# Upper copies of the 32x32 inverse blocks from a transposing VectorE instruction, and level 0 of the inverse on VectorE alone, in a two-layer hybrid decoder step

## The chip, the cores and the metric

The kernel runs on one core of a Trainium2 chip. The metric is the device time of one execution in microseconds (us). Before the change it is 1939.68 us, the median of three runs.

## What is computed

One inference step of a trunk of two layers, over 256 prompt tokens and 8 sample tokens (264 columns in all), everything in float32. Each layer makes one wide input projection of the normed input, feeds four branches with it (retention, gated DeltaNet, a short convolution, pooling), projects each branch back to the model width, merges the four with sigmoid gates and adds an output projection. The change concerns the gated DeltaNet branch, which is computed in chunks, and in each chunk needs the solution of a unit lower triangular system:

```
L = where(strict, einsum('bhnid,bhnjd->bhnij', kb, kc) * decay, 0.0)
A = L + eye(C)
rhs = concatenate([vc * bc[..., None], kb * exp(b)[..., None]], axis=-1)
sol = triangular_solve(A, rhs, left_side=True, lower=True, unit_diagonal=True)
u, w = sol[..., :dv], sol[..., dv:]
...
v_new = u - einsum('bhcd,bhde->bhce', w_n, s)
o = einsum('bhcd,bhde->bhce', qd_n, s) + einsum('bhij,bhje->bhie', attn_n, v_new)
s = s * dl_n[..., None, None] + einsum('bhcd,bhce->bhde', kd_n, v_new)
```

The kernel uses chunks of 128 tokens: 4 heads by 2 chunks give 8 matrices of 128x128 per layer, whose inverses it forms explicitly.

## The kernel before

**The weight stream.** All large products go through one stream of units of 128x512 weights, 4 blocks of 128x128 each. SyncE loads a unit into one of 4 slots of `raw` (L391) once the slot's unit before has been split. ScalarE rounds it to `whi` (L616), VectorE makes the rest `wlo` (L985), and TensorE multiplies, for each block, whi by hi, whi by lo and wlo by hi (L1595 to L1597, 12 matmuls of 264 columns a unit). TensorE waits for `lo_ready` ahead of each unit, ScalarE for `unit_used` before it overwrites a slot of `whi`, SyncE for `lo_ready` before it reloads a slot of `raw`. A unit is split three units ahead of its use: the helper `units(a, b)` does on ScalarE and VectorE `split(j + 3, j + 4)` where TensorE multiplies unit j. In the merge stage, in which the change lies, five units form a product of the gates and one of a branch, and after every fifth VectorE also multiplies the two and adds (`merge_block`, L1367 to L1371).

**The inverse.** It is worked into the merge stage: between the units 14 to 41 of the stage, in seven levels v of four units each (`LEVU`). `E_` holds the 8 matrices, transposed (its upper triangle is used). `TR` holds the inverses of all 32 diagonal blocks of 32x32 (4 per matrix, one on each group of 32 partitions): columns 0 to 7 of it the lower copies, columns 8 to 15 the transposed, upper copies. `packed` is the identity in that layout. Levels 0 to 4 (`SMALL`) double the size of the inverted blocks inside 32x32 from 1 to 32, in this form:

1. the X pass on TensorE (L1836): 32 products of 32x32, E times the lower copy, into bank side[0]; then two units;
2. VectorE multiplies the result by the level's mask into `Xs` (L1465) once `gX_mm` says that the pass is done;
3. the D pass on TensorE (L1864, L1868): 32 products upper copy times Xs, for the lower copies, and 32 products Xs times upper copy, for the upper copies, into the two halves of bank side[1]; then two units;
4. VectorE subtracts both halves from `TR` in one instruction of 128x512 (L1481) and counts `gTR_ready`, on which TensorE waits ahead of the next X pass.

In level 0 `packed` stands in the place of `TR`. A float32 product shows as two records in the trace, so a pass of 32 products has 64. Levels 5 and 6 put the blocks together to 64 and 128 in the tiles `TL` and `TU`, for which GpSimd copies the diagonal blocks (L578, L581) after level 4.

**The order of the work** is the program order on each engine, written out by hand. Ahead of level 0 VectorE makes the last products of `E_` and the attention scores (L1394, L1400), scales the queries (L1458), and splits two units. In level 0 TensorE also makes the first products of the sample tokens (`sample_rows(0)`, L1766) behind the X pass.

In the trace all tiles from the shared memory (`E_`, `TR`, `Xs`) bear the name `share`, and the banks side[0] to side[3] the name `side`.

## Time and profile before

| | us |
|---|---|
| median of 3 runs | 1939.68 |
| lowest, highest | 1937.73, 1941.73 |
| profiled execution, first to last instruction (span) | 1936.7 |
| TensorE (PE) busy in the span | 1907.4 |
| VectorE (DVE) busy | 1306.5 |
| ScalarE (ACT) busy | 1054.5 |
| GpSimd (POOL) busy | 148.4 |

For the profiled execution only its span is listed; what lies around the span in a timed run is not. The busy times of the engines lie beside each other, so they do not add up to the span. The seven levels lie at 399.5 to 457.4 us of the span for the first layer and at 1350.6 to 1409.6 us for the second.

### The profile page before, as it was taken

The numbers are of one execution on the slowest core, as the hardware profiler recorded it, in microseconds if no ns is written. First come the engines' busy times: TensorE is split into PE (matmuls) and PEld (weight loads), VectorE is DVE, ScalarE is ACT, GpSimd is POOL, SyncE is SP. The second block draws the span as 40 slices with busy tenths as digits, with TensorE's granted clock in tenths as the row PEclk, the third lists the DMA queues.
The fourth block names the chain that finished last, engine by engine and source line by source line (L and its number), as shares of the span: only waits on it lengthen the run. The fifth ranks groups of instructions, "written<-read, shape, count | busy, mean of one in ns | idle before, by whom it ended". The sixth has DMA issues, their size and how long they took to land.

```text
span 1936.7 us, 49691 instructions
## 1 busy us (share of the span) xinstructions
PE 1907.4 (98%) x17624; PEld 1880.7 (97%) x17624; DVE 1306.5 (67%) x2462; ACT 1054.5 (54%) x1970; POOL 148.4 (8%) x270
## 2 busy tenths in 40 slices
PE   9999999999999999999999999999999999999996
PEld 8999999999999999999999999999999999999996
DVE  7887677655665665666688776676565665666666
ACT  6556566544555554545555565664356555545554
POOL 1121110001000000000011111110100000000000
PEclk9999999999999999999999999999999999999998
DMA  7655766546666656565656656755566666666664
GB/s 240 186 161 176 215 199 194 181 133 180 192 208 181 189 173 184 178 184 178 182 179 182 174 174 211 220 175 166 152 193 184 209 190 177 178 182 180 178 184 159
DMA packets 186476, 356.49 MB, mean 184 GB/s; under 512 B 21136, under 2 KB 21616, under 8 KB 186320
## 3 DMA queue, kind: packets, MB, share of 16 engines
q1 hardware_dynamic: 178128, 326.03, 56.2%
q0 software_dynamic: 8192, 28.26, 4.7%
q8 instruction: 113, 1.85, 0.4%
q14 instruction: 43, 0.35, 0.1%
HBM read 341.58 MB, written 12.62 MB: 183 GB/s over the span
## 4 chain that ended last, share of the span: by engine, by line
PE 89%; DVE 4%; ACT 3%; DMA 2%; issue 1%; SPq 0%; DVEq 0%; ACTq 0%
PE acc L1595 28%; PE acc L1596 28%; PE acc L1597 27%; DMA raw<-w_stream 2%; DVE wlo L985 2%; ACT whi L616 1%; DVE wide L1008 1%; DVE share L1066 0%; PE side L1656 0%; PE side L1836 0%; PE side L1864 0%; DMA x<-x_in 0%; PE side L1868 0%; ACT act_hi L621 0%; DVE share L1328 0%
## 5 line engine op out<-in xcount | busy, mean ns | idle before, releaser
L985 DVE TENSOR_TENSOR wlo<-raw,whi 128x512 fp32r<-128x512 f32 x1219 | 832.5, 695 | 481.4 <-ACT whi L616 472.9
L616 ACT ACTIVATE whi<-raw 128x512 fp32r<-128x512 f32 x1219 | 754.9, 629 | 643.8 <-PE acc L1597 507.9
L1595 PE MATMUL acc<-act_hi,whi 128*128 128x264 f32 x3328 | 961.5, 289 | 5.3 <-DVE wlo L985 4.1
L1597 PE MATMUL acc<-act_hi,wlo 128*128 128x264 f32 x3328 | 943.5, 284 | 0.0
L1596 PE MATMUL acc<-act_lo,whi 128*128 128x264 f32 x3328 | 943.1, 283 | 0.0
L1595 PEld LDWEIGHTS acc<-act_hi,whi 128*128 128x128 f32 x3328 | 627.3, 188 | 13.9 <-DVE wlo L985 8.9
L1596 PEld LDWEIGHTS acc<-act_lo,whi 128*128 128x128 f32 x3328 | 628.1, 189 | 0.8
L1597 PEld LDWEIGHTS acc<-act_hi,wlo 128*128 128x128 f32 x3328 | 625.0, 188 | 0.0
L1595 PE MATMUL acc<-y_hi,whi 128*128 128x264 f32 x1536 | 439.5, 286 | 1.1 <-DVE wlo L985 1.0
L1596 PE MATMUL acc<-y_lo,whi 128*128 128x264 f32 x1536 | 435.9, 284 | 0.0
L1597 PE MATMUL acc<-y_hi,wlo 128*128 128x264 f32 x1536 | 434.9, 283 | 0.0
L1595 PEld LDWEIGHTS acc<-y_hi,whi 128*128 128x128 f32 x1536 | 289.4, 188 | 3.3 <-issue 2.8
L1596 PEld LDWEIGHTS acc<-y_lo,whi 128*128 128x128 f32 x1536 | 289.6, 189 | 0.3
L1597 PEld LDWEIGHTS acc<-y_hi,wlo 128*128 128x128 f32 x1536 | 288.4, 188 | 0.0
L1369 DVE TENSOR_TENSOR share<-share,acc 128x264 f32<-128x264 f32 x96 | 41.2, 429 | 18.1 <-ACT share L844 10.4
L1371 DVE TENSOR_TENSOR wide<-wide,share 128x264 f32<-128x264 f32 (+1 forms) x96 | 41.6, 433 | 6.2 <-DVE share L1369 2.4
L626 ACT ACTIVATE share<-x 128x264 f32 x32 | 13.6, 425 | 49.8 <-DVEq L1578 49.8
L1066 DVE SCALAR_TENSOR_TENSOR share<-share,par 128x288 f32<-128x288 f32 x72 | 37.4, 519 | 2.0 <-DVE share L1060 1.1
L844 ACT ACTIVATE share<-acc 128x264 f32<-128x264 f32 x96 | 36.2, 377 | 0.2
L992 DVE TENSOR_TENSOR osq<-osq,share 128x264 f32<-128x264 f32 x32 | 13.9, 433 | 23.6 <-ACT share L626 23.6
L1177 DVE RECIPROCAL share<-share 128x264 f32<-128x264 f32 x16 | 28.8, 1797 | 0.0
L558 POOL DMA_DIRECT2D drow_out<-drow x8 | 4.2, 527 | 317.1 <-ACT drow L854 317.1
(290 smaller groups left out, 1112.1 us busy)
## 6 DMA issues: line engine op xcount, KB each, us to landing
raw<-w_stream SPq DMA_DIRECT2D x1220, 256.0 KB, 2.8
state<-ret_in POOLq DMA_DIRECT2D x8, 512.0 KB, 5.5
share<-vrow_out POOLq DMA_DIRECT2D x8, 512.0 KB, 5.9
s_ret<-state POOLq DMA_DIRECT2D x8, 512.0 KB, 4.6
state<-gdn_in POOLq DMA_DIRECT2D x8, 512.0 KB, 5.4
share<-drow_out POOLq DMA_DIRECT2D x8, 512.0 KB, 4.9
s_gdn<-state POOLq DMA_DIRECT2D x8, 512.0 KB, 4.8
x<-x_in SPq DMA_DIRECT2D x4, 528.0 KB, 6.7
```

The source lines that it names most:

```text
L616: sc.activation(whi[:, s, :], raw[:, s, :], ACT.Copy).then_inc(hi_ready, 1)
L844: sc.activation(msig[:, p, :], acc[2 * p][:, 0:N], ACT.Sigmoid).then_inc(bank_free[2 * p], 1)
L985: ve.tensor_tensor(wlo[:, s, :], raw[:, s, :], whi[:, s, :].bitcast(F32), ALU.subtract).then_inc(lo_ready, 1)
L992: ve.tensor_tensor(sq_sum[:, :], sq_sum[:, :], squares[:, buf, :], ALU.add).then_inc(sq_added, 1)
L1008: return ve.scalar_tensor_tensor(out=tile_of(wide, k), in0=tile_of(x, k), scalar=col(par, Q_NG + n * KT + k), in1=rstd[:, :], op0=ALU.mult ...
L1066: ve.scalar_tensor_tensor(out=gconv[:, j, :], in0=gext[:, j, k:k + GC], scalar=col(par, Q_GCW + (it * 3 + j) * GW + k), in1=gconv[:, j, :] ...
L1177: ve.reciprocal(rn2[:, j, :], rn2[:, j, :]).then_inc(grn_step, 1)
L1369: ve.tensor_tensor(mprod[:, p, :], msig[:, p, :], acc[2 * p + 1][:, 0:N], ALU.mult).then_inc(bank_free[2 * p + 1], 1)
L1371: ve.tensor_tensor(dst, dst, mprod[:, p, :], ALU.add).then_inc(merged_ready, 1)
L1595: mm(acc[bank][:, 0:N], w_h, hi[:, k0 + k, :], start=first and k == 0, stop=False)
L1596: mm(acc[bank][:, 0:N], w_h, lo[:, k0 + k, :], start=False, stop=False)
L1597: op = mm(acc[bank][:, 0:N], w_l, hi[:, k0 + k, :], start=False, stop=last and k == UK - 1)
```

## The change

Three things. First, the D passes of levels 1 to 4 make the lower copies alone, 32 products in place of 64. VectorE subtracts half as much (128x256), counts a new semaphore `glower_ready`, waits for it itself, and makes the upper copies from the lower ones with one transposing instruction, which transposes each 32x32 block in place of its own; this one counts `gTR_ready`. TensorE waits for `glower_ready` ahead of an X pass, and for `gTR_ready` ahead of a D pass.

Second, level 0 has no products. With the identity for `TR`, its result is the identity minus the first off-diagonal entry of each pair, so VectorE makes it from `E_`: four multiplications of 32 partitions each by a new constant (minus one at the pairs, `C_UP`), one addition of `packed`, and one transposing instruction from the upper to the lower copies, with waits on its own semaphores (`gfirst_step`, `glower_ready`) between them.

Third, the counts of `gX_mm`, `gX_ready` and `gD_mm` go by six levels in place of seven (`PLEVELS`). Levels 5 and 6 keep their instructions.

```diff
 LEVELS = 7
+PLEVELS = LEVELS - 1
 LEVU = 4
...
 C_MASK = C_PACK + QUAD
-C_DM = C_MASK + SMALL * QUAD
+C_UP = C_MASK + SMALL * QUAD
+C_DM = C_UP + QUAD
...
+        gfirst_step, glower_ready = sem("gfirst_step"), sem("glower_ready")
...
+                lower, upper = TR[:, 0:HC, :], TR[:, HC:2 * HC, :]
                 for v in range(LEVELS):
                     at = LEV0 + v * LEVU
-                    if v < SMALL:
-                        dve.wait_ge(gX_mm, l * LEVELS + v + 1)
+                    if v == 0:
+                        for q in range(0, P, QUAD):
+                            step = con[q:q + QUAD, C_UP:C_UP + QUAD].rearrange("p (c j) -> p c j", c=1)
+                            last = ve.tensor_tensor(upper[q:q + QUAD], E_[q:q + QUAD, :, q:q + QUAD],
+                                                    step.to_broadcast([QUAD, HC, QUAD]), ALU.mult)
+                        last.then_inc(gfirst_step, 1)
+                        dve.wait_ge(gfirst_step, l * 2 + 1)
+                        ve.tensor_tensor(upper, upper, packed.rearrange("p (c j) -> p c j", c=1).to_broadcast([P, HC, QUAD]),
+                                         ALU.add).then_inc(gfirst_step, 1)
+                        dve.wait_ge(gfirst_step, l * 2 + 2)
+                        ve.transpose(lower.rearrange("p c j -> p (c j)"), upper.rearrange("p c j -> p (c j)")).then_inc(glower_ready, 1)
+                        dve.wait_ge(glower_ready, l * SMALL + 1)
+                        dve.sem_inc(gTR_ready, 1)
+                    elif v < SMALL:
+                        dve.wait_ge(gX_mm, l * PLEVELS + v)
                         mask = con[:, C_MASK + QUAD * v:C_MASK + QUAD * (v + 1)]
                         ve.tensor_tensor(Xs[:, :, 0:QUAD], side[0][:, 0:HC * QUAD].rearrange("p (c j) -> p c j", c=HC),
                                          mask.rearrange("p (c j) -> p c j", c=1).to_broadcast([P, HC, QUAD]),
...
-                    dve.wait_ge(gD_mm, l * LEVELS + v + 1)
-                    if v < SMALL:
-                        old = TR[:, :, :]
-                        if v == 0:
-                            old = packed.rearrange("p (c j) -> p c j", c=1).to_broadcast([P, 2 * HC, QUAD])
-                        ve.tensor_tensor(TR[:, :, :], old, side[1][:, :].rearrange("p (c j) -> p c j", c=2 * HC),
-                                         ALU.subtract).then_inc(gTR_ready, 1)
+                    if v:
+                        dve.wait_ge(gD_mm, l * PLEVELS + v)
+                    if 0 < v < SMALL:
+                        ve.tensor_tensor(lower, lower, side[1][:, 0:HC * QUAD].rearrange("p (c j) -> p c j", c=HC),
+                                         ALU.subtract).then_inc(glower_ready, 1)
+                        dve.wait_ge(glower_ready, l * SMALL + v + 1)
+                        ve.transpose(upper.rearrange("p c j -> p (c j)"), lower.rearrange("p c j -> p (c j)")).then_inc(gTR_ready, 1)
...
                 for v in range(LEVELS):
                     at = LEV0 + v * LEVU
-                    if v:
+                    if 0 < v < SMALL:
+                        pe.wait_ge(glower_ready, l * SMALL + v)
+                        for c, q in quads():
+                            op = mm(side[0][q:q + QUAD, c * QUAD:(c + 1) * QUAD], E_[q:q + QUAD, c, q:q + QUAD],
+                                    TR[q:q + QUAD, c, :], start=True, stop=True, tile_position=(q, q))
+                    elif v == 5:
                         pe.wait_ge(gTR_ready, l * LEVELS + v)
-                    if v < SMALL:
-                        for c, q in quads():
-                            t = TR[q:q + QUAD, c, :] if v else packed[q:q + QUAD, :]
-                            op = mm(side[0][q:q + QUAD, c * QUAD:(c + 1) * QUAD], E_[q:q + QUAD, c, q:q + QUAD], t,
-                                    start=True, stop=True, tile_position=(q, q))
-                    elif v == 5:
                         for c in range(HC):
                             for q in (0, 64):
                                 op = mm(side[0][q + QUAD:q + 2 * QUAD, c * QUAD:(c + 1) * QUAD],
                                         E_[q:q + QUAD, c, q + QUAD:q + 2 * QUAD], TR[q:q + QUAD, c, :],
                                         start=True, stop=True, tile_position=(q, q + QUAD))
...
                     units(at, at + 2)
-                    pe.wait_ge(gX_ready, l * LEVELS + v + 1)
+                    if v:
+                        pe.wait_ge(gX_ready, l * PLEVELS + v)
                     if v == 2:
                         pe.wait_ge(gos_copied, l * BT + 1)
-                    if v < SMALL:
+                    if 0 < v < SMALL:
+                        pe.wait_ge(gTR_ready, l * LEVELS + v)
                         for c, q in quads():
-                            t = TR[q:q + QUAD, HC + c, :] if v else packed[q:q + QUAD, :]
-                            mm(side[1][q:q + QUAD, c * QUAD:(c + 1) * QUAD], t, Xs[q:q + QUAD, c, 0:QUAD],
-                               start=True, stop=True, tile_position=(q, q))
-                        for c, q in quads():
-                            t = TR[q:q + QUAD, HC + c, :] if v else packed[q:q + QUAD, :]
-                            op = mm(side[1][q:q + QUAD, (HC + c) * QUAD:(HC + c + 1) * QUAD], Xs[q:q + QUAD, c, 0:QUAD], t,
+                            op = mm(side[1][q:q + QUAD, c * QUAD:(c + 1) * QUAD], TR[q:q + QUAD, HC + c, :], Xs[q:q + QUAD, c, 0:QUAD],
                                     start=True, stop=True, tile_position=(q, q))
...
+    con[:, C_UP:C_UP + QUAD] = -1.0 * ((row % 2 == 0) & (tok == row + 1))
```

On VectorE, the stretch from the two splits ahead of level 0 to the first instruction that waits in level 1. In the names, the digit behind `side` is the bank. Before:

```order
L985 TENSOR_TENSOR wlo<-raw,whi 128x512 [waits hi_ready] x2
L1465 TENSOR_TENSOR share<-side0,con 128x8x32 [waits gX_mm]
L985 TENSOR_TENSOR wlo<-raw,whi 128x512 [waits hi_ready]
L1369 TENSOR_TENSOR share<-share,acc1 128x264 [waits bank_free0,unit_used]
L1371 TENSOR_TENSOR wide<-wide,share 128x264 [waits bank_free1]
L985 TENSOR_TENSOR wlo<-raw,whi 128x512 [waits hi_ready]
L1481 TENSOR_TENSOR share<-con,side1 128x512 [waits gD_mm]
L985 TENSOR_TENSOR wlo<-raw,whi 128x512 [waits hi_ready] x2
L1465 TENSOR_TENSOR share<-side0,con 128x8x32 [waits gX_mm]
```

and of the change:

```order
L988 TENSOR_TENSOR wlo<-raw,whi 128x512 [waits hi_ready] x2
L1469 TENSOR_TENSOR share<-share,con 32x256 x4
L1473 TENSOR_TENSOR share<-share,con 128x256 [waits gfirst_step]
L1476 STREAM_TRANSPOSE share<-share 128x256 [waits gfirst_step]
L988 TENSOR_TENSOR wlo<-raw,whi 128x512 [waits glower_ready,hi_ready]
L1372 TENSOR_TENSOR share<-share,acc1 128x264 [waits bank_free0,unit_used]
L1374 TENSOR_TENSOR wide<-wide,share 128x264 [waits bank_free1]
L988 TENSOR_TENSOR wlo<-raw,whi 128x512 [waits hi_ready] x3
L1482 TENSOR_TENSOR share<-side0,con 128x8x32 [waits gX_mm]
```

Six instructions now stand together ahead of the split of unit 17 (the first split behind them), and nothing in level 0 waits for TensorE any more.

On TensorE, the rows of level 0 and the start of level 1 that wait for something, with what follows them at once; the matmuls of the units are left out. Before:

```order
L1836 MATMUL side<-con,share 32x32 [waits gattn_ready]
L1836 MATMUL side<-con,share 32x32 x31
L1766 MATMUL side<-state,gqkv 2x128 [waits state_loaded]
...
L1864 MATMUL side<-share,con 32x32 [waits gX_ready]
L1864 MATMUL side<-share,con 32x32 x31
L1868 MATMUL side<-con,share 32x32 x32
...
L1836 MATMUL side<-share 32x32 [waits gTR_ready]
L1836 MATMUL side<-share 32x32 x31
```

and of the change:

```order
L1783 MATMUL side<-state,gqkv 2x128 [waits state_loaded,gattn_ready]
...
L1851 MATMUL side<-share 32x32 [waits glower_ready]
L1851 MATMUL side<-share 32x32 x31
...
L1883 MATMUL side<-share 32x32 [waits gTR_ready,gX_ready]
L1883 MATMUL side<-share 32x32 x31
```

Both passes of level 0 are gone, the four units run on behind the sample products, and a D pass (the last two rows, of level 1) has 32 products in place of 64.

## Rows read from the trace of the kernel before

**Rows 1.** The page: busy time of the engines, and the chain that ended last.
```profile
PE 1907.4 (98%) x17624; PEld 1880.7 (97%) x17624; DVE 1306.5 (67%) x2462; ACT 1054.5 (54%) x1970; POOL 148.4 (8%) x270
...
PE 89%; DVE 4%; ACT 3%; DMA 2%; issue 1%; SPq 0%; DVEq 0%; ACTq 0%
```
**Rows 2.** The waits of TensorE, whole span: us in total, times, longest us.
```profile
PE acc L1595 <- DVE wlo L985: 5.1, 8, 1.0
PE side L1791 <- DVE kdec L1445: 4.1, 2, 2.1
```
**Rows 3.** Windows of levels 0, 1 (layer 1) and 0 (layer 2): busy us, clock, DMA.
```profile
399.51:408.16 8.65, 8.65 (x259) 8.06 (x257) 5.17 (x10) 3.08 (x6) 0.00 (x0) 1.00 0.63 161
408.16:416.44 8.28, 8.28 (x245) 7.92 (x243) 4.45 (x12) 3.97 (x9) 0.00 (x0) 1.00 0.46 129
...
1350.62:1359.26 8.64, 8.64 (x258) 8.05 (x257) 5.58 (x11) 3.08 (x6) 0.00 (x0) 1.00 0.59 165
```
**Rows 4.** The chain in order of time, level 0: start, us, what.
```profile
399.79 0.68 PE side L1836 x50
...
404.12 0.65 PE side L1864 x48
404.77 0.57 PE side L1868 x34
405.34 0.32 PE acc L1595
```
**Rows 5.** Timeline of TensorE, level 0: first product of unit 14, last of 15.
```profile
400.95 0.39 PE L1595 MATMUL acc<-y_hi,whi 128*128 128x264 f32 x1
...
403.84 0.28 PE L1597 MATMUL acc<-act_hi,wlo 128*128 128x264 f32 x1
```
**Rows 6.** Timeline of VectorE, levels 0 and 1.
```profile
399.13 1.29 DVE L985 TENSOR_TENSOR wlo<-raw,whi 128x512 fp32r<-128x512 f32 x2
...
402.71 0.43 DVE L1369 TENSOR_TENSOR share<-share,acc 128x264 f32<-128x264 f32 x1
403.17 0.43 DVE L1371 TENSOR_TENSOR wide<-wide,share 128x264 f32<-128x264 f32 x1
...
413.65 0.69 DVE L1481 TENSOR_TENSOR share<-share,side 128x512 f32<-128x512 f32 x1 [0.80 <-PE side L1868]
...
416.01 0.69 DVE L985 TENSOR_TENSOR wlo<-raw,whi 128x512 fp32r<-128x512 f32 x1 [1.07 <-ACT whi L616]
```
**Rows 7.** Timeline of VectorE, level 5: three instructions on 32 partitions each.
```profile
446.05 0.42 DVE L1486 TENSOR_SCALAR TL<-side 32x256 f32<-32x256 f32 x1 [0.41 <-PE side L1876]
446.48 0.41 DVE L1487 TENSOR_SCALAR TU<-side 32x256 f32<-32x256 f32 x1
446.90 0.42 DVE L1488 TENSOR_SCALAR TU<-side 32x256 f32<-32x256 f32 x1
```
**Rows 8.** VectorE's groups by shape: busy us, mean ns, idle before.
```profile
L1177 DVE RECIPROCAL share<-share 128x264 f32<-128x264 f32 x16 | 28.8, 1797 | 0.0
...
L1506 DVE COPY pstate<-side 128x128 f32<-128x128 f32 x8 | 2.3, 292 | 2.5 <-PE side L1908 2.4
```
**Rows 9.** Timeline of ScalarE, level 0: the split of unit 17.
```profile
401.37 0.62 ACT L616 ACTIVATE whi<-raw 128x512 fp32r<-128x512 f32 x1
```
**Rows 10.** The page: issue to landing of a unit of weights, us in the last column.
```profile
raw<-w_stream SPq DMA_DIRECT2D x1220, 256.0 KB, 2.8
```
**Rows 11.** Timeline of GpSimd behind level 4: the last copies to `TU`.
```profile
440.22 2.07 POOL L581 COPY TU<-share 32x256 f32<-32x256 f32 x4
```
**Rows 12.** Windows ahead of the levels: length, TensorE busy us, clock, DMA.
```profile
386.00:388.00 2.00, 1.11 (x7) 0.54 0.40 109
388.00:390.00 2.00, 2.00 (x11) 0.50 0.46 131
390.00:392.00 2.00, 2.00 (x11) 0.50 0.00 0
392.00:394.00 2.00, 2.00 (x15) 0.76 0.00 0
```

More of the change, by code:

```diff
@@ L880, in _ @@
                     if v == 5:
-                        act.wait_ge(gX_mm, l * LEVELS + v + 1)
+                        act.wait_ge(gX_mm, l * PLEVELS + v)
                         sc.activation(Xs[:, :, 0:QUAD], side[0][:, 0:HC * QUAD].rearrange("p (c j) -> p c j", c=HC),
@@ L884, in _ @@
                     if v == 6:
-                        act.wait_ge(gX_mm, l * LEVELS + v + 1)
+                        act.wait_ge(gX_mm, l * PLEVELS + v)
                         sc.activation(Xs[64:P, :, :].rearrange("p c j -> p (c j)"), side[0][64:P, :],
@@ L1475, in _ @@
                     units(at + 1, at + 2)
-                    dve.wait_ge(gD_mm, l * LEVELS + v + 1)
-                    if v < SMALL:
-                        old = TR[:, :, :]
-                        if v == 0:
-                            old = packed.rearrange("p (c j) -> p c j", c=1).to_broadcast([P, 2 * HC, QUAD])
-                        ve.tensor_tensor(TR[:, :, :], old, side[1][:, :].rearrange("p (c j) -> p c j", c=2 * HC),
-                                         ALU.subtract).then_inc(gTR_ready, 1)
-                    elif v == 5:
-                        lower = side[1][:, 0:HC * QUAD].rearrange("p (c j) -> p c j", c=HC)
-                        upper = side[1][:, HC * QUAD:2 * HC * QUAD].rearrange("p (c j) -> p c j", c=HC)
-                        ve.tensor_scalar(TL[32:64, :, 0:32], lower[32:64, :, :], -1.0, None, ALU.mult)
-                        ve.tensor_scalar(TU[0:32, :, 32:64], upper[0:32, :, :], -1.0, None, ALU.mult)
-                        ve.tensor_scalar(TU[64:96, :, 96:128], upper[64:96, :, :], -1.0, None, ALU.mult).then_inc(gTR_ready, 1)
-                    else:
+                    if v:
[5 more added lines that the diff above has]
+                        ve.transpose(upper.rearrange("p c j -> p (c j)"), lower.rearrange("p c j -> p (c j)")).then_inc(gTR_ready, 1)
+                    elif v == 5:
+                        below = side[1][:, 0:HC * QUAD].rearrange("p (c j) -> p c j", c=HC)
+                        above = side[1][:, HC * QUAD:2 * HC * QUAD].rearrange("p (c j) -> p c j", c=HC)
+                        ve.tensor_scalar(TL[32:64, :, 0:32], below[32:64, :, :], -1.0, None, ALU.mult)
+                        ve.tensor_scalar(TU[0:32, :, 32:64], above[0:32, :, :], -1.0, None, ALU.mult)
+                        ve.tensor_scalar(TU[64:96, :, 96:128], above[64:96, :, :], -1.0, None, ALU.mult).then_inc(gTR_ready, 1)
+                    elif v == 6:
                         ve.tensor_scalar(TU[0:64, :, 64:P], side[1][0:64, :].rearrange("p (c j) -> p c j", c=HC), -1.0, None,
@@ L1843, in _ @@
                                         start=True, stop=True, tile_position=(q, q + QUAD))
-                    else:
+                    elif v == 6:
+                        pe.wait_ge(gTR_ready, l * LEVELS + v)
                         pe.wait_ge(gdiag_ready, l + 1)
@@ L1848, in _ @@
                                     start=True, stop=True, tile_position=(0, 64))
-                    op.then_inc(gX_mm, 1)
+                    if v:
+                        op.then_inc(gX_mm, 1)
                     if v == 0:
@@ L1878, in _ @@
                                         start=True, stop=True, tile_position=(q + QUAD, q))
-                    else:
+                    elif v == 6:
                         for c in range(HC):
@@ L1882, in _ @@
                                     start=True, stop=True, tile_position=(64, 0))
-                    op.then_inc(gD_mm, 1)
+                    if v:
+                        op.then_inc(gD_mm, 1)
                     units(at + 2, at + LEVU)
```

2 lines of the change are left out of this document (added).

## The prediction

> **What bounds the kernel now.** I read the page first: TensorE is busy for 98% of the span, and 89% of the chain that ended last is TensorE's [rows 1]. VectorE and ScalarE have a third and almost half of the span free. Then TensorE's own waits: it waits 5.1 us in all for the split of a weight unit, in 8 places, and its longest wait is 2.1 us, for VectorE ahead of the head products (L1791) [rows 2]. So time taken from TensorE's list should come off the end, and time added to VectorE should cost nothing, unless it makes one of those few waits longer. Third, the windows of single levels: in level 0 and level 1 TensorE is busy from end to end (8.65 of 8.65 us, 8.28 of 8.28 us) at the full clock, 2.4 GHz, while VectorE works 5.2 and 4.4 us; level 0 of the second layer is the same within 0.01 us [rows 3], so I work out one layer and double it. Last, the chain in order of time, in which each piece is what the end would gain if it were gone, and the timelines of TensorE and VectorE, for the dates by which splits are needed.
>
> **What goes from TensorE.** In the chain of level 0 the X pass takes 0.68 us, the D pass 0.65 and 0.57 us for its two halves of 64 records, and the first product of the unit behind the D pass 0.32 us [rows 4]. In a unit a product follows the one before in about 2.89 / 23 = 0.126 us (403.84 less 400.95, 23 products on) [rows 5], so the change from small to large products costs 0.32 - 0.126 = 0.19 us.
> - Level 0, X pass: 0.68 us. The change of form in front of it stays, since the sample products follow.
> - Level 0, D pass: 0.65 + 0.57 + 0.19 = 1.41 us; here units 15 and 16 become neighbours.
> - Levels 1 to 4, the upper copies: the second half of the D pass goes, 4 x 0.57 = 2.28 us. The change of form stays.
>
> That is 4.37 us a layer, 8.74 us in all. Bounds for the third term: a D pass of 32 products may shrink only to the length of an X pass of 32 products, 1.22 - 0.68 = 0.54 us, or by half, 0.61 us; this makes the sum 8.5 to 9.1 us. I take 0.57, the piece that the chain shows.
>
> The Trainium skill, "TensorE: Matmul & The Clock Gate", section on packing small matmuls, gives about 4 ns as what one more tile adds to a packed group; the chain's piece is 0.57 us / 64 = 8.9 ns a record, so the trace does not agree. By the page's 4 ns the sum would be 2 x (0.26 + 0.51 + 0.19 + 4 x 0.26) = 4.0 us.
>
> **What VectorE gets, level 0.** It is free for level 0 at 399.13 + 1.29 = 400.42 us [rows 6]; nothing there waits for TensorE, for `E_` is ready. The four multiplications each start in another group of 32 partitions. The only rows of that kind are those of level 5, which follow each other in 0.43 and 0.42 us [rows 7]: 4 x 0.43 = 1.72 us. The addition I take as the add of 264 columns, 0.43 us, with 0.03 us for the wait on its own semaphore (403.17 less 402.71 + 0.43) [rows 6], and the same again for the transposing instruction, which no row shows. Its bounds: not below the copy of half as many columns, 0.29 us, and not above the reciprocal of 264 columns, 1.80 us, the slowest row of that size [rows 8]; I take 0.43 because it moves 256 columns once, as the add does. Level 0 then ends at 400.42 + 1.72 + 0.46 + 0.46 = 403.06 us, and behind it the split of unit 17 takes 0.69 us, to 403.75 us.
>
> The Trainium skill, "VectorE: DVE Perf Modes", section on the three transpose paths, has 311 ns for a 128x128 bf16 transpose; an estimate of twice that, 0.62 us, would leave the sum at 8.7 us.
>
> **When TensorE needs it.** Without the X pass unit 14 starts 0.68 us earlier, at 400.27 us, and the last product of unit 15 at 403.16 us [rows 5]; unit 16 follows at 403.29 and unit 17 at 403.29 + 12 x 0.126 = 404.80 us. The split of 17 is 1.05 us early. ScalarE's part of it was there at 401.37 + 0.62 = 401.99 us and comes no later [rows 9]. The next things in VectorE's queue are the merge of unit 14's product (0.86 us) and the splits of 18 to 20, of which TensorE wants 18 only after level 1's X pass, past 406.9 us. The X pass of level 1 needs the lower copies at 404.80 + 1.5 = 406.3 us, 3.2 us after they are made. SyncE reloads the slot of unit 17 about 1 us later than now; a load lands in 2.8 us [rows 10], about 406.6 us, and unit 21 is four units and two passes behind 17, past 412 us. With a transposing instruction of 1.80 us the split of 17 ends at 405.12 us: TensorE waits 0.32 us a layer, and the gain falls to 8.1 us.
>
> **What VectorE gets, levels 1 to 4.** In place of 0.69 us for 512 columns [rows 6] it has 0.43 + 0.03 + 0.43 = 0.89 us. The subtraction alone lets the next X pass go, so that comes 0.26 us earlier than now. The transposed copies are wanted two units, an X pass and two more units later, over 6 us. The split behind them waited 1.07 us for ScalarE [rows 6] and covers the 0.20 us. GpSimd begins its copies after level 4 some 0.2 us later; they ended at 440.22 + 2.07 = 442.29 us [rows 11], before VectorE took even the D pass of level 5, at 446.05 us [rows 7], and level 6 is the first that needs them. So I cost all of it at nothing; the cover is the splits' lead of three units (3 x 1.5 us).
>
> **The sum.** 8.74 us off a span of 1936.7 us gives 1928.0 us. The span lies 3.0 us under the median of the runs; I take the gain off the median: 1939.7 - 8.7 = **1931.0 us**. Two measurements of this kernel can be told apart from about 0.2%, 3.9 us; the three runs lie 4.0 us apart, so I allow 2 us for the medians.
>
> **The rivals.**
> - *Forecast:* the passes leave with their full length; 1930.6 to 1931.2 us by the bounds, 1931.6 with a slow transpose. 0.82.
> - *The small products overlap more than the chain shows,* and each record taken away returns 4 ns, as by the page above: 1939.7 - 4.0 = 1935.7 us. Against it: the halves of the D pass stand in the chain at 8.9 to 10 ns a record, in a row with no overlap [rows 4]. 0.05.
> - *Hidden anyway:* the stream of weights cannot come faster, and TensorE waits later for what it gained now: 1939.7 us. For it: a load takes 2.8 us of the 5.8 us in which a slot comes round. Against it: the 16 DMA engines are busy 0.46 to 0.63 in these windows [rows 3], and TensorE hardly ever waits for a split [rows 2]. 0.06.
> - *Slower:* a new wait for the split of unit 17, long enough that the clock falls. Ahead of the levels TensorE stood for 2.1 and 0.9 us [rows 2], and the granted clock was then 0.54, 0.50, 0.50 and 0.76 in four windows of 2 us [rows 12], where 0.50 is the level of 1.2 GHz: a loss of 2 x (0.46 + 0.50 + 0.50 + 0.24) = 3.4 us. A wait of 3 us at unit 17 in each layer costs 2 x (3.0 + 3.4) = 12.8 us, 4.1 more than is gained: 1943.8 us. It decides once VectorE's level 0 lasts 2.64 + 1.05 + 3.0 = 6.7 us, which needs a transposing instruction of some 4.5 us, two and a half times the reciprocal, or one issued block by block; the program has it as one instruction of 128x256. 0.04.
> - That the passes are still there is excluded by the program order. 0.03 are left for a gain of over 11 us.
>
> **How the numbers follow.** Faster takes the forecast, the larger gain and about a third of the second case: 0.86. Same takes the rest of that and the hidden case: 0.10. Slower: 0.04. The range: 1930.6 to 1931.6 us with 2 us for the medians is 1928.6 to 1933.6 us; I stretch it to 1928.0 for shorter waits elsewhere and to 1935.0 us towards the second and third cases.
>
> **What would show it.** Right: no small products between the two units ahead of level 0 and level 1 but the sample products; level 0's window 6.6 us, levels 1 to 4 7.7 us, TensorE busy in all of them at clock 1.00; six VectorE instructions of about 2.6 us together, the transposing one near 0.43 us. Wrong: a wait of TensorE for the split near unit 17 or for the lower copies, a transposing instruction of over 1.5 us, windows of the levels that shrink by less than 0.5 us, or the same windows and a longer merge stage behind them.

## The result, and the profile after

The first four runs of the changed kernel have a median of 1927.35 us (1924.78 to 1929.79), beside 1938.70 us for the kernel before on the same chip: ratio 0.9938, 95% interval 0.9925 to 0.9951. The forecast was 1931.0 us, range 1928.0 to 1935.0: faster, as said, but 0.65 us below the range. The changed kernel was run twice more, each time beside the kernel before, with medians of 1930.74 and 1927.68 us; over all 15 runs its mean is 1929.2 us, that of 88 runs of the kernel before 1940.0 us. The difference of the means is 10.7 us, uncertain by some 1.7 us by the spread of the two sets; 8.7 had been forecast.

Lines of the changed kernel have moved: L985 is L988 now, L1836 L1851, L1864 L1883, L1766 L1783, L1595 to L1597 L1612 to L1614.

The page of the changed kernel, busy time and chain, which answers to [rows 1]:

```profile
PE 1897.2 (98%) x16728; PEld 1871.8 (97%) x16728; DVE 1309.9 (68%) x2478; ACT 1054.4 (55%) x1970; POOL 147.6 (8%) x270
...
PE 87%; DVE 5%; DMA 3%; ACT 3%; issue 1%; SPq 0%; DVEq 0%; ACTq 0%; POOLq 0%
```

TensorE has 896 records and 10.2 us less, VectorE 3.4 us more, and TensorE is still the bound. Its waits (us in total, times, longest), beside [rows 2]:

```profile
PE acc L1612 <- DVE wlo L988: 5.7, 9, 1.1
PE side L1808 <- DVE kdec L1448: 4.3, 2, 2.2
```

There is no wait for the lower copies, for the transposed ones, or for unit 17; the two old waits are 0.6 and 0.2 us longer in this profile, and none of them lies in the levels. The windows of level 0 and level 1 in the first layer, and of level 0 in the second (length, busy us of TensorE, its weight loads, VectorE, ScalarE, GpSimd; clock, DMA, GB/s), beside [rows 3]:

```profile
399.25:405.79 6.54, 6.54 (x65) 6.17 (x65) 6.24 (x13) 3.08 (x6) 0.00 (x0) 1.00 0.49 143
405.79:413.53 7.74, 7.74 (x180) 7.38 (x179) 5.29 (x14) 3.98 (x9) 0.00 (x0) 1.00 0.69 201
1346.81:1353.35 6.54, 6.54 (x67) 6.17 (x66) 6.24 (x14) 3.09 (x6) 0.00 (x0) 1.00 0.56 160
```

Level 0 takes 6.54 us in both layers, 6.6 being forecast, and level 1, from its X pass to the next, 7.74 us (7.7), with TensorE busy from end to end at clock 1.00. VectorE is now almost as busy there (6.24 of 6.54 us). Its timeline in level 0 and level 1, beside [rows 6]:

```profile
400.37 1.70 DVE L1469 TENSOR_TENSOR share<-share,con 32x256 f32<-32x256 f32 x4
402.10 0.42 DVE L1473 TENSOR_TENSOR share<-share,con 128x256 f32<-128x256 f32 x1
402.56 0.45 DVE L1476 STREAM_TRANSPOSE share<-share 128x256 f32<-128x256 f32 x1
403.17 0.69 DVE L988 TENSOR_TENSOR wlo<-raw,whi 128x512 fp32r<-128x512 f32 x1 [0.16 <-DVE share L1476]
...
410.54 0.42 DVE L1496 TENSOR_TENSOR share<-share,side 128x256 f32<-128x256 f32 x1 [0.26 <-PE side L1883]
411.00 0.45 DVE L1499 STREAM_TRANSPOSE share<-share 128x256 f32<-128x256 f32 x1
```

The six instructions of level 0 last from 400.37 to 403.01 us, the 2.64 us that the prediction worked out, and the transposing instruction takes 0.45 us (0.43 taken). And the chain of the changed kernel, beside [rows 4]: the sample products, the first product behind them, the X pass and the sample product behind it in level 1.

```profile
399.32 0.55 PE side L1783 x16
399.87 0.32 PE acc L1612
...
405.86 0.68 PE side L1851 x50
406.54 0.37 PE side L1791 x2
...
409.81 0.68 PE side L1883 x50
```

No small product is left between the sample products and level 1. The last row is level 1's D pass of 32 products: it has 0.68 us as the X pass has, not 0.65, and so have all eight passes of the layer.

### The profile page after: what moved, and what is told of

Read it like the earlier page. It is cut to its first block, busy times and chain, and to the rows that moved or that the text cites. A ratio compares the mean times of both kernels' runs of the same rounds, so it can differ in the third digit from the quotient of the medians.

```text
span 1927.7 us, 47925 instructions
## 1 busy us (share of the span) xinstructions
PE 1897.2 (98%) x16728; PEld 1871.8 (97%) x16728; DVE 1309.9 (68%) x2478; ACT 1054.4 (55%) x1970; POOL 147.6 (8%) x270
## 4 chain that ended last, share of the span: by engine, by line
PE 87%; DVE 5%; DMA 3%; ACT 3%; issue 1%; SPq 0%; DVEq 0%; ACTq 0%; POOLq 0%
PE acc L1612 28%; PE acc L1613 27%; PE acc L1614 27%; DMA raw<-w_stream 2%; DVE wlo L988 2%; ACT whi L619 1%; DVE wide L1011 1%; PE side L1673 0%; DVE share L1069 0%; DMA x<-x_in 0%; DVE state L1249 0%; PE side L1851 0%; PE side L1883 0%; DVE share L1331 0%; DMA share<-vrow_out 0%
## 5 line engine op out<-in xcount | busy, mean ns | idle before, releaser
L988 DVE TENSOR_TENSOR wlo<-raw,whi 128x512 fp32r<-128x512 f32 x1219 | 831.8, 695 | 477.1 <-ACT whi L619 467.6
L1612 PE MATMUL acc<-act_hi,whi 128*128 128x264 f32 x3328 | 961.2, 289 | 5.5 <-DVE wlo L988 4.7
L1614 PE MATMUL acc<-act_hi,wlo 128*128 128x264 f32 x3328 | 944.1, 284 | 0.0
L1612 PEld LDWEIGHTS acc<-act_hi,whi 128*128 128x128 f32 x3328 | 627.8, 189 | 13.5 <-DVE wlo L988 7.9
L1614 PEld LDWEIGHTS acc<-act_hi,wlo 128*128 128x128 f32 x3328 | 625.4, 188 | 0.0
L1612 PE MATMUL acc<-y_hi,whi 128*128 128x264 f32 x1536 | 439.5, 286 | 1.1 <-DVE wlo L988 1.0
L1614 PE MATMUL acc<-y_hi,wlo 128*128 128x264 f32 x1536 | 434.9, 283 | 0.0
L1612 PEld LDWEIGHTS acc<-y_hi,whi 128*128 128x128 f32 x1536 | 289.4, 188 | 3.3 <-issue 2.7
L1614 PEld LDWEIGHTS acc<-y_hi,wlo 128*128 128x128 f32 x1536 | 288.4, 188 | 0.0
L1372 DVE TENSOR_TENSOR share<-share,acc 128x264 f32<-128x264 f32 x96 | 41.1, 428 | 18.0 <-ACT share L847 10.4
```

Source lines behind the costliest of these rows:

```text
L988: ve.tensor_tensor(wlo[:, s, :], raw[:, s, :], whi[:, s, :].bitcast(F32), ALU.subtract).then_inc(lo_ready, 1)
L1372: ve.tensor_tensor(mprod[:, p, :], msig[:, p, :], acc[2 * p + 1][:, 0:N], ALU.mult).then_inc(bank_free[2 * p + 1], 1)
L1612: mm(acc[bank][:, 0:N], w_h, hi[:, k0 + k, :], start=first and k == 0, stop=False)
L1614: op = mm(acc[bank][:, 0:N], w_l, hi[:, k0 + k, :], start=False, stop=last and k == UK - 1)
```

## Experiments

For each kernel one measure is free of what varies elsewhere in a run: the stretch from the first sample product of level 0 to the same product of the next head behind level 6. Before, in layer 1, it reads

```profile
400.41 0.62 PE L1766 MATMUL side<-state,gqkv 128*2 128x128 f32 x16
...
457.42 0.62 PE L1766 MATMUL side<-state,gqkv 128*2 128x128 f32 x16
```

so 57.01 us; and after,

```profile
399.25 0.62 PE L1783 MATMUL side<-state,gqkv 128*2 128x128 f32 x16
...
452.73 0.62 PE L1783 MATMUL side<-state,gqkv 128*2 128x128 f32 x16
```

53.48 us. "By list" in the table is 53.48 us and the pieces that a kernel has more: 0.54 us for a second half of a D pass, 0.68 for a pass, 0.19 for a change of form. (The X pass of level 0 lies ahead of the stretch.)

| kernel | layer 1 | layer 2 | by list |
|---|---|---|---|
| before | 57.01 | 57.96 | 57.05 |
| before_again | 57.17 | 57.56 | 57.05 |
| before_fill | 57.87 | 57.66 | 57.05 |
| after, after_again, after_third, after_fill | 53.48 | 53.48 | 53.48 |
| level0_only | 56.41 | 56.20 | 55.64 |
| upper_only | 54.38 | 54.38 | 54.35 |
| split | 58.75 | 59.36 | 58.70 |
| twice | 63.19 | 64.21 | 57.80 |

### Both kernels again, and without the waits ahead of the levels

The time after was 3.65 us under the forecast. Either the first runs were low by chance, or 3 us more were gained. The clock ahead of the levels differs between profiles: after, the row that answers to the third of [rows 12] has 0.73 in place of 0.50.

```profile
390.00:392.00 2.00, 2.00 (x14) 2.00 (x13) 0.00 (x0) 0.00 (x0) 0.00 (x0) 0.73 0.00 0
```

So both kernels were run again, unchanged and with large products that fill TensorE's waits for `kdec` (the product into `side` is overwritten):

```diff
+                    for _ in range((0, 14, 6, 0)[h]):
+                        mm(side[h - 1][:, 0:N], act_hi[:, 0, 0:P], act_hi[:, 0, :], start=True, stop=True)
                     products(h)
```

> The kernel before, unchanged, once more, to have its runs one by one with their clocks. Theory A (the change saves what leaves TensorE's list, 8.5 us, and the rest of the measured 11 us is how much half-clock time ahead of the levels a run happens to get): 1938 us within 2, runs spread over 3 to 5 us, and the shorter runs have the higher mean clock. Theory B (the change saves 3 us more in the same place every time): the same time, but the spread does not go with the clock.

> The changed kernel, unchanged, once more. Theory A: over more runs the difference to the kernel before comes down from 11.4 us towards 8.5 to 9.5 us (1929 us if before is 1938 us). Theory B: it stays at 11 to 12 us (1927 us).

> The kernel before with 14 and 6 extra large products ahead of the second and third head products, where TensorE stands idle for 2.0 and 0.9 us; their results are overwritten. Theory A: TensorE no longer stands there, the half-clock stretch behind it is gone from the profile, and the kernel takes 1.5 to 5 us less than before, in runs that lie closer together (within 2 us). Theory B: the idle time is only filled, the time does not change by more than 1 us.

> The changed kernel with the same extra products. Theory A: without the half-clock stretches the difference to the kernel before with the extra products is the passes alone, 8.5 to 9.5 us. Theory B: that difference is still 11 to 12 us.

| kernel | median, us | runs | ratio to before | interval |
|---|---|---|---|---|
| before_again | 1940.11 (1937.75 to 1944.65) | 11 | 1.0006 | 0.9995 to 1.0016 |
| after_again | 1930.74 (1926.69 to 1935.04) | 5 | 0.9959 | 0.9946 to 0.9973 |
| before_fill | 1937.25 (1934.57 to 1940.18) | 11 | 0.9991 | 0.9982 to 1.0000 |
| after_fill | 1930.39 (1929.37 to 1931.90) | 5 | 0.9954 | 0.9940 to 0.9967 |

The second set of the changed kernel lies on the forecast, so the first was partly low by chance. What the chance is shows in the clocks that are on record for single runs, and theory A is right there: shorter runs have the higher mean granted clock. With a third set (after_third, below), the changed kernel's 8 runs at 0.996 or 0.997 took 1927.0 us in the mean and its 6 runs at 0.994 or less 1932.4 us; of the kernel before, 23 runs at 0.996 or 0.997 took 1938.0 us and 25 at 0.994 or less 1942.1 us. At like clock the kernels differ by 10.9 and 9.8 us, so the clock spreads the runs but does not make the gain.

The fill did what it should: in before_fill the wait for `kdec` falls from 4.1 us in two places to 0.9 us in one, and the window of [rows 12] that had 0.50 now has

```profile
390.00:392.00 2.00, 2.00 (x18) 2.00 (x18) 0.69 (x1) 1.53 (x2) 0.00 (x0) 1.00 0.05 8
```

That is worth 1.7 us before (0 to 3.5 by the interval; 1.5 to 5 expected, in runs within 2 us, where they lie 5.6 us apart), and nothing that can be seen after: after_fill and after_again agree. The comparison that was to decide came out as neither theory said: the two filled kernels differ by 7.3 us in the mean, uncertain by 1.3, where A had 8.5 to 9.5 and B 11 to 12. In their profiles the stretches of the levels (table above) differ by 8.6 us as without the fill; against that TensorE waited some 9.4 us in the first 400 us of after_fill, and 6.6 in before_fill, so part of the 7.3 lies far from the change. Why the difference shrank stays in part open. Against the stretch ahead of the levels as the source of the gain stand the runs without the fill, in which both kernels have a mean clock of 0.995. Where the profiles show the difference is in the levels: 53.48 us to the hundredth in every profile of the changed kernel, but 57.0 to 58.0 us before, in six stretches. The timeline of the kernel before shows why, in an X pass and a D pass of layer 2:

```profile
1367.74 0.50 PE L1836 MATMUL side<-share 32*32 32x32 f32 x35
1368.70 0.44 PE L1836 MATMUL side<-share 32*32 32x32 f32 x29 [0.46 <-issue]
...
1381.51 0.45 PEld L1868 LDWEIGHTS side<-share 32*32 32x32 f32 x41 [0.16 <-issue]
```

In the midst of a pass, after 35 of 64 records, TensorE stands for 0.46 us and waits for nothing that the profile shows. The mean of the six stretches is 57.54 us, 0.5 above the list. No profile of the changed kernel has such a row within a pass. This made the new theory: besides the list, gaps. What they wait for is found below.

### Either half of the change alone

level0_only makes level 0 on VectorE and leaves D passes of 64 products in levels 1 to 4; upper_only keeps the products of level 0 but has D passes of 32 and the transposing instruction in all five levels. level0_only has, in the D pass of levels 1 to 4, unlike the changed kernel:

```diff
+                            mm(side[1][q:q + QUAD, c * QUAD:(c + 1) * QUAD], TR[q:q + QUAD, HC + c, :], Xs[q:q + QUAD, c, 0:QUAD],
+                               start=True, stop=True, tile_position=(q, q))
+                        for c, q in quads():
+                            op = mm(side[1][q:q + QUAD, (HC + c) * QUAD:(HC + c + 1) * QUAD], Xs[q:q + QUAD, c, 0:QUAD],
+                                    TR[q:q + QUAD, HC + c, :], start=True, stop=True, tile_position=(q, q))
```

and upper_only, in the X pass:

```diff
-                    if 0 < v < SMALL:
+                    if v < SMALL:
...
+                                    TR[q:q + QUAD, c, :] if v else packed[q:q + QUAD, :], start=True, stop=True, tile_position=(q, q))
```

> Only the second part of the change: level 0 on VectorE, while the D passes of levels 1 to 4 keep their 64 products (and the one subtraction of 128x512). List theory (every piece taken from TensorE's list returns its length in the chain): 2 x (0.68 + 1.41) = 4.2 us under the kernel before, ratio 0.9978, and the stretch from the sample products of level 0 to those behind the levels is 57.0 - 1.4 = 55.6 us in each layer. Rival, gap theory (part of the gain of the whole change came from idle gaps between small products, of 0.16 to 0.56 us, for which the profile shows no cause, and which stand in the long passes of 64 products): the long passes are still here in four of five levels, so gaps are still found, 0.2 to 0.6 us a layer, and the gain stays near 4.2 us, while the other half of the change alone gains more than its list says.

> Only the first part of the change, in all of levels 0 to 4: level 0 keeps its products, but every D pass has 32 products, and the upper copies come from the transposing instruction. List theory: 5 x 0.54 us a layer, since a D pass of 32 products took 0.68 us in the changed kernel and 1.22 before, so 5.4 us under the kernel before, ratio 0.9972, and a stretch of 57.0 - 2.7 = 54.3 us in each layer. Gap theory: no idle gap inside the passes is left, and the stretch is 54.3 us in every profile, where that of the kernel before was 57.0 to 58.0 us: 0.4 us a layer more, 6.2 us in all. Together with level 0 alone it should give the sum of the whole change less the piece that both take away, 2 x 0.54 us.

level0_only: 1936.18 us (1930.70 to 1939.38, 12 runs), ratio 0.9973, interval 0.9961 to 0.9986: 5.2 us gained (2.7 to 7.6), by list 4.2. upper_only: 1933.12 us (1928.46 to 1939.96, 12 runs), ratio 0.9963, interval 0.9949 to 0.9977: 7.2 us gained (4.5 to 9.9), by list 5.4. The times agree with the list, but are too wide to separate it from the gap theory. The stretches do so: upper_only has 54.38 us in both layers, 0.03 over the list and no gap; level0_only has 0.77 and 0.56 us over the list, and the waits of TensorE name them:

```profile
PE side L1884 <- issue: 0.9, 2, 0.5
```

L1884 is the second half of its D pass. So both theories hold together: the pieces come off with their lengths in the chain, and with the short D passes the gaps are gone as well; taking away the products of level 0 alone does not remove them. The two gains together, less the 1.1 us that both take away, are 11.3 us, the whole change within its uncertainty.

### A late split of unit 17

The prediction's rival on the other side was a wait at unit 17, priced at 3.4 us of half clock beside its own length. More transposing instructions, one behind the other, make it (8 in more8):

```diff
+                        for again in range(4):
+                            ve.transpose(lower.rearrange("p c j -> p (c j)"), upper.rearrange("p c j -> p (c j)")).then_inc(gfirst_step, 1)
+                            dve.wait_ge(gfirst_step, l * 6 + 3 + again)
```

> The changed kernel with four more transposing instructions in level 0 of each layer, one behind the other: some 4 x 0.48 = 1.9 us more on VectorE ahead of the split of unit 17, which in the changed kernel ended 0.4 us (layer 1) and 0.8 us (layer 2) ahead of the unit's first product. Wait theory (a late split costs its lateness alone): TensorE waits 1.5 and 1.1 us there, 2.6 us in all over the changed kernel. Clock theory (the rival of the prediction: the granted clock falls behind the wait): another 1.7 to 3.4 us in each layer in which it falls, 4 to 9 us over the changed kernel. If the splits had more lead than the traces show: no wait, no loss.

> As before with eight more transposing instructions: some 3.8 us more on VectorE, so waits of 3.4 and 3.0 us for the split of unit 17. Wait theory: 6.4 us over the changed kernel. Clock theory: 6.4 + 2 x 3.4 = 13.2 us over the changed kernel, so some 4 us over the kernel before, with windows at a granted clock near 0.5 behind the wait in both layers.

more4: 1932.89 us (1930.94 to 1936.58, 10 runs), ratio 0.9961, interval 0.9950 to 0.9973. more8: 1939.10 us (1935.87 to 1943.29, 10 runs), ratio 0.9994, interval 0.9979 to 1.0008. In the timeline of TensorE, more4 waits in layer 1 and layer 2

```profile
405.99 0.39 PE L1615 MATMUL acc<-act_hi,whi 128*128 128x264 f32 x1 [0.73 <-DVE wlo L988]
...
1356.82 0.39 PE L1615 MATMUL acc<-act_hi,whi 128*128 128x264 f32 x1 [1.41 <-DVE wlo L988]
```

and more8

```profile
407.69 0.39 PE L1615 MATMUL acc<-act_hi,whi 128*128 128x264 f32 x1 [3.33 <-DVE wlo L988]
...
1361.86 0.39 PE L1615 MATMUL acc<-act_hi,whi 128*128 128x264 f32 x1 [3.02 <-DVE wlo L988]
```

The stretch of more4 is 54.46 and 55.17 us, 0.98 and 1.69 over the changed kernel: the wait (0.73 and 1.41 us, where 1.5 and 1.1 had been expected) and 0.25 to 0.28 us, since the first product behind a wait takes 0.39 us where the next one in a row starts after 0.12. Here only the lateness counts. In more8 the stretches are 58.47 and 56.80 us, 4.99 and 3.32 more. In layer 2 that is again the wait and 0.30 us; in layer 1 it is 3.33 + 0.27 and 1.4 us besides, and the windows behind the wait (columns as above) show the clock:

```profile
406.00:408.00 2.00, 0.31 (x2) 0.31 (x3) 1.78 (x4) 0.00 (x0) 0.00 (x0) 1.00 0.00 0
408.00:410.00 2.00, 2.00 (x12) 2.00 (x10) 2.00 (x4) 0.00 (x0) 0.00 (x0) 0.53 0.48 129
410.00:412.00 2.00, 2.00 (x71) 1.70 (x71) 0.79 (x3) 1.49 (x5) 0.00 (x0) 0.62 0.86 257
...
1360.00:1362.00 2.00, 0.14 (x1) 0.14 (x2) 1.78 (x5) 0.00 (x0) 0.00 (x0) 1.00 0.00 0
1362.00:1364.00 2.00, 2.00 (x69) 1.86 (x72) 1.97 (x5) 0.00 (x0) 0.00 (x0) 1.00 0.51 124
```

After 3.33 us of waiting the granted clock was 0.53 and 0.62 in the next four microseconds, near the level of 1.2 GHz; after 3.02 us it stayed at 1.00, that is 2.4 GHz. So in this profile the clock rival is right in kind in one layer of two and too dear in price: 1.4 us there, not 3.4. The price had been read in the first layer alone; in the second layer of the same profile the clock fell for a shorter time ahead of the levels, a loss of 2 x (0.38 + 0.47) = 1.7 us:

```profile
1338.00:1340.00 2.00, 1.77 (x8) 1.50 (x8) 0.69 (x3) 1.25 (x3) 0.00 (x0) 0.62 0.73 212
1340.00:1342.00 2.00, 1.72 (x9) 1.75 (x9) 1.93 (x9) 0.00 (x0) 0.00 (x0) 0.53 0.39 122
```

The two stretches of more8 together lose 8.3 us where the prediction reckoned 12.8, and the kernel comes out as the one before, not slower. (By the times more8 lies 9.9 us over the mean of the changed kernel, 1929.2 us, and more4 3.7 us.)

### What brings the gaps

Two kernels change the number of small products and the length of a pass apart from each other. twice is the changed kernel with each product of the X and D passes issued twice; split is the kernel before with a unit between the two halves of a D pass.

In twice:

```diff
-                        for c, q in quads():
+                        for c, q in quads() + quads():
                             op = mm(side[0][q:q + QUAD, c * QUAD:(c + 1) * QUAD], E_[q:q + QUAD, c, q:q + QUAD],
...
+                        for c, q in quads():
+                            mm(side[1][q:q + QUAD, (HC + c) * QUAD:(HC + c + 1) * QUAD], TR[q:q + QUAD, HC + c, :], Xs[q:q + QUAD, c, 0:QUAD],
+                               start=True, stop=True, tile_position=(q, q))
```

and in split:

```diff
                                start=True, stop=True, tile_position=(q, q))
+                        units(at + 2, at + 3)
                         for c, q in quads():
...
-                    units(at + 2, at + LEVU)
+                    units(at + 2 + (v < SMALL), at + LEVU)
```

> The changed kernel with every X pass and every D pass of levels 1 to 4 made of 64 products in place of 32: each product is issued a second time, the D pass's into the half of the bank that now stands empty. List theory: 8 passes a layer get 0.54 us longer, so the stretch from the sample products of level 0 to those behind the levels goes from 53.48 to 57.8 us in both layers alike, and the time 8.6 us over the changed kernel. Gap theory by length of pass (idle gaps without a shown cause come in passes of 64 products, at 0.3 to 0.9 us a layer where four or five passes have 64): with eight such passes the stretch is 58.2 to 59.5 us and differs between layers, with at least two gaps in the profile, and the time is 10 to 12 us over the changed kernel. Were the gaps a matter of the two forms of operand order in the D pass of before (upper copy times Xs, then Xs times upper copy), none would show here.

> The kernel before with a unit of large products put between the two halves of each D pass of levels 0 to 4, so that no pass has more than 32 products; as many products as before. List theory: each second half costs a pass of its own, 0.68 + 0.19 in place of 0.54 us, 0.33 x 5 = 1.65 us a layer on a stretch that is 57.05 us without gaps: 58.7 us and 3.3 us over the kernel before, less what gaps go. Gap theory by length of pass: no gaps left, 58.7 us in both layers alike, so only some 2.3 us over the kernel before. If gaps come with the number of small products in the levels, whatever the passes: gaps remain here, and the two layers differ.

> The changed kernel once more, word for word, beside the two others on one chip. If the forecast of 1931.0 us holds and the first four runs were low by chance, the median lies between 1929 and 1932 us and the ratio between 0.995 and 0.997. If the first four were typical, it lies under 1928 us. The stretch of the levels should be 53.48 us in both layers, with no gap inside a pass.

| kernel | median, us | runs | ratio to before | interval |
|---|---|---|---|---|
| twice | 1949.89 (1945.98 to 1954.71) | 6 | 1.0056 | 1.0037 to 1.0075 |
| split | 1942.67 (1939.05 to 1948.20) | 12 | 1.0016 | 1.0003 to 1.0030 |
| after_third | 1927.68 (1926.43 to 1935.15) | 6 | 0.9951 | 0.9932 to 0.9970 |

twice lies 20.7 us above the mean of the changed kernel, where the list gives 8.6 and I had expected up to 12. Its stretches are 5.4 and 6.4 us over the list, and TensorE's waits and timeline show what that is:

```profile
PE side L1851 <- issue: 2.9, 2, 1.7
PE side L1886 <- issue: 2.8, 2, 1.6
...
PE acc L1613 <- issue: 1.6, 2, 0.8
...
PE acc L1614 <- issue: 1.4, 1, 1.4
```

```profile
416.53 1.17 PE L1851 MATMUL side<-share 32*32 32x32 f32 x115
418.85 0.32 PE L1851 MATMUL side<-share 32*32 32x32 f32 x13 [1.15 <-issue]
```

Seven gaps, all in the levels, are 8.6 us of idle time; one is in the midst of a pass after 115 of 128 records, and three lie among the large products of a unit, so it isn't a matter of the operands. The rest of the 5.4 and 6.4 us is some 0.2 us at the restart behind each gap and, in layer 2, half clock behind the last two gaps (0.78 and 1.70 us, within 5 us), a loss of 2 x (0.11 + 0.50 + 0.25) = 1.7 us:

```profile
1396.00:1398.00 2.00, 1.93 (x18) 1.89 (x19) 1.02 (x2) 0.00 (x0) 0.00 (x0) 0.89 0.00 0
1398.00:1400.00 2.00, 2.00 (x11) 2.00 (x11) 0.69 (x1) 0.63 (x1) 0.00 (x0) 0.50 0.55 135
1400.00:1402.00 2.00, 2.00 (x132) 1.76 (x131) 0.00 (x0) 0.63 (x1) 0.00 (x0) 0.75 0.53 134
```

In layer 1 the gaps stand at 414.9, 418.9, 439.3 and 443.1 us: two and two, some 24.4 us apart, whatever the work there. Nor are they a matter of a pass's length alone: split has no pass over 32 products, yet its layer 2 is 0.66 us over the list, with a gap in an X pass:

```profile
1381.93 0.34 PE L1836 MATMUL side<-share 32*32 32x32 f32 x17 [0.23 <-issue]
```

That refutes the gap theory as I had put it (by length of pass) and leaves the number of small products in the levels: of levels 0 to 4, 256 products a layer give no gap, 320 (upper_only) none, 384 (level0_only) 0.7 us a layer, 480 (before) 0.5 us, 512 (twice, all in four levels) 5.9 us over the list, the half clock included. Between 384 and 480 it does not rise; the six stretches before scatter from 0 to 0.9 us, and level0_only has two.

What the gaps wait for can be read from the times of the DMA packets, which each trace holds. The page lists a queue of instructions, here (packets, MB, share) before, after and in twice:

```profile
q8 instruction: 113, 1.85, 0.4%
```

```profile
q8 instruction: 106, 1.74, 0.4%
```

```profile
q8 instruction: 114, 1.87, 0.4%
```

These packets bring TensorE its instructions, 256 records in each (a product's record and a weight load's count as one each). The changed kernel has 1792 records of TensorE fewer than the one before, and 7 packets fewer; twice has 2048 records and 8 packets more than the changed kernel, level0_only 1024 and 4, upper_only 512 and 2; more4 and more8, which add VectorE instructions alone, have its 106. And the gaps stand where a new packet begins, shortly behind its landing. In twice:

| gap ended at, us | length, us | last packet landed at, us | records since the gap before |
|---|---|---|---|
| 414.85 | 1.39 | 413.51 | |
| 418.85 | 1.15 | 417.47 | 256 |
| 439.31 | 0.83 | 438.00 | 1280 |
| 443.14 | 1.20 | 441.86 | 257 |
| 1371.00 | 1.58 | 1369.54 | |
| 1392.33 | 0.78 | 1390.93 | 1280 |
| 1396.07 | 1.70 | 1394.74 | 256 |

Within one record these are 1 and 5 packets. All profiles together have 15 such gaps of over 0.15 us ahead of a product: each ends 1.20 to 1.47 us after a packet has landed, though packets come some 4 us apart and more. The two gaps in layer 1 of before_fill are 1024 records apart, and those in layer 2 of before and before_again, two profiles of one kernel, end at records 942 and 686 from the first sample product on, 256 apart. Counted on from a gap in steps of 256 records, TensorE reaches the first record of a packet 10 to 20 us after the packet landed in the first layer outside the levels; in the levels this lead shrinks, and the gaps stand where it has come down to 1.2 to 1.5 us. So the gaps are waits of TensorE for its own instructions, which the views call "issue".

This also says where they come, as an estimate from these numbers. From its X pass to the next, level 1 has 359 records in 7.74 us in the changed kernel, so TensorE uses up a packet in 5.5 us; before, 486 records in 8.27 us, a packet in 4.4 us; in twice 615 records, in 8.8 us by list, a packet in 3.7 us. Ahead of the gaps of twice the packets landed 3.8 to 4.5 us apart. So twice asks for instructions faster than they came, the kernel before (and level0_only, whose levels 1 to 4 have the same products) almost as fast, and the changed kernel has room: in the first layer of three of its profiles one packet has a lead of 1.4 to 2.0 us, and all others have 2.8 us or more.

after_third was to tell whether the first four runs were low by chance. Its stretch is 53.48 us again. Its median, under 1928 us, speaks by the expectation for the first result, its mean of 1929.3 us does not: four of its runs, at a clock of 0.996 or 0.997, took 1926.4 to 1927.8 us, the two at 0.993 and 0.992 took 1931.9 and 1935.2 us. A median of so few runs turns on how many fall to either side.

## Why the prediction came out as it did

- **The bound** held: time taken from TensorE's list came off the end, and TensorE is busy throughout the levels.
- **The X pass of level 0, 0.68 us,** came as said; level 0's window is 6.54 us (6.6 said), level 1's 7.74 us (7.7 said).
- **The D pass of level 0, 1.41 us,** fits: upper_only, which keeps a short D pass there, is 0.90 us longer than the changed kernel in both layers, against 0.68 + 0.19 = 0.87 by list, and the rest of the 1.41 is the half of 0.54.
- **The upper copies, 4 x 0.57 us,** are 4 x 0.54: the D pass shrank to the length of an X pass, 0.68 us, the lower of the two bounds. This error of 0.12 us a layer went the other way. The list is thus 2 x (0.68 + 1.41 + 2.16) = 8.5 us. The Trainium skill, "TensorE: Matmul & The Clock Gate", section on packing small matmuls, has about 4 ns for one more tile of a group; here 64 records took 0.54 us, 8.4 ns each, so the trace does not agree with it, and that rival fell.
- **VectorE's level 0, 2.64 us,** was right to the hundredth. The transposing instruction took 0.45 us. (The Trainium skill, "VectorE: DVE Perf Modes", section on the transpose paths, prices bf16 alone; my estimate of 0.62 us from it was too high.) The lead of unit 17's split was not 1.05 us: the split ends at 403.86 us and the unit's first product starts 11 products of 0.121 us ahead of 405.58, at 404.25, so 0.39 us; 0.8 us in layer 2. VectorE began level 0 1.12 us after the sample products, where I had 0.69. No wait came of it, but more4 shows how near it is.
- **Levels 1 to 4 on VectorE** took 0.91 us (0.89 said) and were hidden.
- **What failed** is, first, the step from the sum to the range: "so I allow 2 us for the medians". Medians of the same changed kernel were 1927.35, 1930.74 and 1927.68 us, and single runs lay 10.4 us apart (1924.78 to 1935.15), longer at a lower mean clock, so three runs 4.0 us apart did not show the spread. That the first four fell out of the range is in part the draw of the runs. Second, the sum put a term at nothing: "the passes leave with their full length" counted the pieces of one chain without gaps, and the waits for instructions that the kernel before has in the levels, 0.5 us a layer in the mean of six stretches, went too. With them the gain is 8.5 + 1.0 = 9.5 us, and 1940.0 - 9.5 = 1930.5 us; the mean of 15 runs is 1929.2, within the 1.7 us. At equal clock (a line through all runs whose clock is on record) the difference is 10.9 us, uncertain by 1.0, so 1.4 us more may have been gained; no profile shows where, and that stays open. The gaps could have been read: the profile before had the row at 1368.70 us, but I doubled the first layer after comparing level 0 alone, the one level in which the two agreed.

## What to carry to other kernels

Take the price of a removed pass from the chain, with the bound that a shorter pass goes by its own kind of pass, not by half. Compare the whole stage in all its repetitions, not one window: a hundredth in one level hid 0.95 us over seven. Idle time marked as waiting for nothing inside a run of small matmuls can be a wait for the engine's own instructions: count its records per us against the packets of the instruction queue. Near the limit, taking small products away gains more than their length (here 1.0 us), and adding them costs more (here 11.8 us in twice). Note the clock of each run before comparing medians of a few.

## What was not expected of the hardware

- TensorE can wait for its own instructions: 15 gaps of 0.2 to 1.7 us, where many 32x32 products stand between large ones, each 1.20 to 1.47 us behind the landing of a packet of 256 records. They cost 0.5 us a layer before, none after, and 4.1 to 4.6 us a layer with 512 small products in four levels, besides the restarts and the half clock behind them.
- The times of single runs go with their mean granted clock: from 0.994 or less to 0.996 or more the changed kernel's mean falls by 5.3 us, that of the kernel before by 4.2 us.
- In more4 and more8 the first product behind a wait costs 0.25 to 0.30 us more than one in a row, whatever the length of the wait (0.73 to 3.33 us).
- Waits of 3.33 and 3.02 us in the same place of the two layers: behind the first the granted clock was 0.53 and 0.62 for two windows, behind the second 1.00. In twice the clock fell behind gaps of 0.78 and 1.70 us in layer 2, and did not behind those of 0.83 and 1.20 us in layer 1. What decides was not tried.
